# Moving the spatial products and the gated outputs of a gMLP inside the projection blocks of a decoder layer

### Which function is being tuned?

```python
h = x @ W_in                      # columns [q | k | v | u | z], 512 each
u = gelu(h[..., 1536:2048]); z = gelu(h[..., 2048:])
A = dilated_attention(rope(q), rope(k), v)

def _chunked_gmlp(u, z, ln_z_g, ln_z_b, w_s, b_s):
    zn = _layernorm(z, ln_z_g, ln_z_b)
    zc = zn.reshape(b, s // 128, 128, 8, 64)
    mixed = einsum('gij,bcjgd->bcigd', w_s * causal, zc) + transpose(b_s)
    return u * mixed.reshape(b, s, 512)

mix = concat(A, B) @ W_o          # then LN1, conv feed-forward, LN2, embedding gate, LN3
```

### What does the change do?

In a uz block that follows a uz block (uz1 to uz4), the spatial products stood behind each of the four u groups. Now the first stands ahead of the first u group, the second behind the second u group, the third behind the fourth, and the last behind the first z group. In a qkv block the last spatial product moves from behind the last v group to behind the first qk group. VectorE's order for the chunks of uz0 to uz3 becomes: after the four statistics and two affines, the first gated output, the third affine, the second output, the fourth affine, the third and fourth outputs. For uz4 to uz7 it stays: four affines, then the outputs with the rotary steps between them.

```diff
             if what == "uz":
                 x_wait(t8)
+                if chunks[0] is not None:
+                    spatial(chunks[0])
                 for c in range(4):
                     project(("u", t8, c))
-                    if chunks[c] is not None:
-                        spatial(chunks[c])
+                    if c == 1 and chunks[1] is not None:
+                        spatial(chunks[1])
+                    if c == 3 and chunks[2] is not None:
+                        spatial(chunks[2])
                 for c in range(4):
                     project(("z", t8, c))
+                    if c == 0 and chunks[3] is not None:
+                        spatial(chunks[3])
             else:
...
                 project(("v", t8, 3))
-                spatial(chunks[3])
                 for c in range(8):
                     project(("qk", t8, c))
+                    if c == 0:
+                        spatial(chunks[3])
...
             z_stats(i + 2)
             z_affine(i + 1)
             z_stats(i + 3)
+            if t8 < 4:
+                z_out(i)
+                z_affine(i + 2)
+                z_out(i + 1)
+                z_affine(i + 3)
+                z_out(i + 2)
+                z_out(i + 3)
+                continue
             z_affine(i + 2)
             z_affine(i + 3)
             z_out(i)
```

### What does the profiler show before the change?

The page is one execution under the profiler, slowest core; times in us unless marked ns, Lnnn a source line. Parts: engine busy times, 40 slices in busy tenths (PEclk is TensorE's granted clock), DMA queues, the critical chain, the costliest instruction groups (busy, mean ns, idle before and its releaser), DMA issues.

```text
span 1988.0 us, 36659 instructions; the slowest of 8 cores (1969.6 to 1988.0 us)
## 1 busy us (share of the span) xinstructions
PE 1831.1 (92%) x11679; PEld 878.7 (44%) x11848; DVE 1132.1 (57%) x1510; ACT 854.4 (43%) x1544; POOL 225.7 (11%) x473
## 2 busy tenths in 40 slices
PE   4899999898798989999999999999999999999993
PEld 1444444444454444444444444444444444444441
DVE  4753445454344556467557648738728737746735
ACT  3422233334566555245345435525515516525522
POOL 1421201011011000001010110110100100100001
PEclk9999999999799899999999999999999999999997
DMA  8764152564747653656556566575574674674551
GB/s 258 122 109 64 43 117 54 97 107 60 134 72 139 178 185 112 204 166 206 174 190 212 166 215 187 149 249 156 178 270 134 189 257 126 201 225 152 158 177 43
DMA packets 207575, 309.84 MB, mean 156 GB/s; under 512 B 78048, under 2 KB 90592, under 8 KB 205920
## 3 DMA queue, kind: packets, MB, share of 16 engines
q1 hardware_dynamic: 195456, 273.20, 45.0%
q0 software_dynamic: 11104, 32.19, 11.4%
q10 hardware_dynamic: 832, 2.10, 0.4%
HBM read 318.22 MB, written 43.38 MB: 182 GB/s over the span
## 4 chain that ended last, share of the span: by engine, by line
PE 76%; issue 5%; DVE 5%; DMA 5%; ACT 4%; SPq 3%; POOL 0%; DVEq 0%; ACTq 0%; POOLq 0%; another core or an unknown queue 0%
PE ps L678 24%; PE ps L689 14%; PE ps L429 8%; PE ps L610 5%; PE ps L654 5%; PE ps L514 4%; PE ps L425 4%; PE ps L643 2%; PE ps L574 2%; PE ps L554 2%; DMA wog<-tape 2%; SPq L1428 2%; PE ps L534 2%; DMA stage<-xT 1%; PE ps L543 1%
## 5 line engine op out<-in xcount | busy, mean ns | idle before, releaser
L678 PE MATMUL ps<-CC,ring 128*128 128x512 bf16 x2749 | 623.1, 380 | 11.7 <-DVE gT L1233 3.0
L678 PEld LDWEIGHTS ps<-CC,ring 128*128 128x128 bf16 x2816 | 274.3, 98 | 334.2 <-issue 17.5
L689 PE MATMUL ps<-ring,gT 128*128 128x512 bf16 x1378 | 305.9, 379 | 5.0 <-DMA ring<-tape 2.7
L941 ACT ACTIVATE cacc<-cacc 128x512 f32<-128x512 f32 x176 | 110.9, 630 | 306.5 <-DVE cacc L1216 306.5
L1213 DVE SCALAR_TENSOR_TENSOR cacc<-abuf,cwb,cacc 128x512 f32<-128x512 f32 x176 | 131.9, 750 | 143.6 <-ACT cacc L934 143.4
L689 PEld LDWEIGHTS ps<-ring,gT 128*128 128x128 bf16 x1408 | 136.8, 98 | 171.7 <-issue 10.6
L852 ACT ACTIVATE junk<-x,mvr 128x1024 bf16<-128x1024 f32 x96 | 109.5, 1141 | 206.1 <-POOL mvr L1328 206.1
L931 ACT COPY abuf<-ps 128x512 f32<-128x512 f32 x176 | 102.6, 583 | 169.2 <-PE ps L678 169.1
L1233 DVE TENSOR_TENSOR gT<-cacc,ps 128x512 bf16<-128x512 f32 x176 | 120.4, 684 | 72.0 <-ACT cacc L941 69.7
L876 ACT ACTIVATE PT<-ps 128x1024 bf16<-128x1024 f32 (+1 forms) x124 | 122.8, 1012 | 84.1 <-PE ps L514 82.6
L1162 DVE SCALAR_TENSOR_TENSOR x<-x,ps 128x1024 f32<-128x1024 f32 x32 | 37.8, 1219 | 188.4 <-PE ps L689 188.4
(11 more groups left out here) (133 smaller groups left out, 2033.4 us busy)
## 6 DMA issues: line engine op xcount, KB each, us to landing
ring<-tape SPq DMA_DIRECT2D x648, 256.0 KB, 3.8
wog<-tape SPq DMA_DIRECT2D x112, 256.0 KB, 5.4
tape<-wch POOLq DMA_DIRECT2D x84, 256.0 KB, 19.3
x<-x SPq DMA_DIRECT2D x32, 512.0 KB, 4.2
out<-x SPq DMA_DIRECT2D x32, 512.0 KB, 3.8
stage<-xT SPq DMA_DIRECT2D x14, 512.0 KB, 11.6
vscr<-vst SPq DMA_DIRECT2D x32, 128.0 KB, 2.0
VBa<-vscr SPq DMA_DIRECT2D x8, 512.0 KB, 10.1
```

The lines of the kernel that those rows point to most:

```text
L678: ins = pe.matmul(ps[:, 2 * half + f % 2, :], lhsT=ring[m % NR][:, 128 * kc:128 * (kc + 1)], rhs=CC[:, kc, 512 * w:512 * (w + 1)], start=( ...
L689: ins = pe.matmul(ps[:, down_bank(tt) + hf, :], lhsT=gT[:, f, 128 * tt:128 * (tt + 1)], rhs=ring[m % NR][:, 512 * hf:512 * (hf + 1)], star ...
```

### How fast was the old version?

| what | value |
|---|---|
| median of 3 runs | 1993.38 us (1989.9 to 2134.98) |
| profiled execution, time | 1989.52 us |
| profiled execution, span of the slowest core (core 2) | 1988.0 us |
| spans of the other cores | 1969.6 to 1987.0 us |
| TensorE (PE) busy | 1831.1 us, 92% |
| VectorE (DVE) busy | 1132.1 us, 57% |
| ScalarE (ACT) busy | 854.4 us, 43% |
| GpSimd (POOL) busy | 225.7 us, 11% |
| granted TensorE clock, mean by core | 0.968 to 0.976 of full speed |

### What did the forecast say?

The prediction took TensorE as pacer of the projections, stopping only for VectorE. Savings of 4.8 us in qkv and 5.1 us in uz, about 10 us together, took 1993.4 us to 1983 us, range 1975 to 1991.

### Did it help?

Run time went down by 0.61%.

The changed kernel takes 1977.49 us (median of 9 runs) against 1990.54 us for the kernel before (9 runs). The ratio is 0.9939, 95% interval 0.9919 to 0.9959: 12.1 us less by the ratio, between 8.2 and 16.1. In some executions the cores of one die ran at a lower clock, and these (2134.98 and 2047.31 us of the kernel before) are left out of the ratio.

A forecast was written before the change was run, and what follows sets the result against it.

The forecast's parts named there:

- TensorE is the pacer, and its waits for VectorE go: Projections, first 260 us: TensorE sets the pace; its spatial products idle 12.4 us for gated outputs, removable by moving work.
- "only": Where the change acts, TensorE was claimed to stop for VectorE and for no other engine.
- The qkv term: Four qkv blocks: last product goes behind a qk group of some 1.9 us, removing waits of about 1.2 us each: -4.8 us.
- The uz term: Blocks uz2, uz3, uz4: the 2.5 us wait goes, 0.8 us a block is paid back, 5.1 us saved in all.
- The first part of the 0.8 us: Head of a uz block: the first product waits about 0.4 us for the first normalised tile.
- The second part: Last gated output ends after the next block's first z arrives, so statistics and head slip by up to another 0.5 us.
- The row at 78.76 us: Timeline reading: last z group starts at 78.76, its matmuls are issued until 79.6, first normalised tile ready at 79.83.
- the 0.4 us: Forecast wait of the first spatial product at a uz block's head, for the normalised tile ready at 79.83 us.
- the waits of 7.6 us in uz2, uz3 and uz4: Total read from the timeline for three TensorE waits for the first gated output; the other 4.8 us went to qkv.
- The gain reaches the end: The attention follows the projections on TensorE, so about 10 us saved there should shorten the whole kernel: 1993.4 to 1983 us.
- The way to slower: VectorE becomes pacer, heads held 3.5 us instead of 2.5 us, qkv savings meet weights not landed: 1996 us; no separate chance.

### Why was the prediction right, and which of its terms was too small?

The forecast was 1983 us, a gain of about 10 us; the kernel took 1977.49 us, a gain of 12.1 us by the ratio to the kernel before (8.2 to 16.1). That the two gains lie only 2 us apart is in part luck: in the blocks that the change touches the gain was 13.8 us, with one term of the sum 3.6 us too small, and scatter in the rest of the kernel took some of it back.

The main cause of the gain: in the projections TensorE stopped seven times for a gated output on VectorE that frees a PSUM bank for a spatial product, 12.4 us in all by the profile of the slowest core and 12.2 to 12.4 us on the others (three waits of about 2.5 us in uz blocks, four of 1.2 us in qkv blocks). After the change none of these waits is left on any core, and TensorE loses 1.1 us at the heads of three blocks instead (slowest core). The stretch from the end of uz1 to the attention's first score product shrank from 217.2 to 203.5 us, by 13.8 us in the mean of the eight cores.

- The step "TensorE is the pacer, and its waits for VectorE go" was right. With VectorE's order put back alone the uz blocks took 16.52 us in the mean, with the places of the uz products put back alone 16.94 us, with both new 16.06 us (each time but for at most one longer block of 24); before they took 18.16 us where the clock held. So the places on TensorE alone save 1.6 us a block, VectorE's order alone 1.2 us, and both 2.1 us. That TensorE stops "only" for VectorE held on the core that was read (0.2 us for ScalarE there), but not on all: on two other cores it also stood 2.7 and 3.5 us for ScalarE's eviction of a v group. The change left such waits as they were, 0.9 us in the mean of the cores before and 1.0 us after.
- The qkv term, 4.8 us, was right: the four sections with a qkv block became 5.1 us shorter, and with the last spatial product of these blocks put back alone the four waits came back with 4.9 us and the sections were 4.5 us longer.
- The uz term was mis-sized: 5.1 us forecast (2.5 us saved and 0.8 us paid back, three times), 8.7 us measured. Two things make up the difference. First, less is paid back: where the clock held, a block became 2.1 us shorter, so about 0.4 us of the 2.5 us came back and not 0.8. The first part of the 0.8 us is there, since the heads wait 0.3 to 0.5 us for the first normalised tile. The second part, up to 0.5 us for later statistics, is not: the first statistics do start later, as foreseen, but the second statistics still wait for ScalarE (0.26 us in uz3 of core 2, where it was 0.75 us), so the delay falls into time that was idle anyway. Second, the sum had no term for the clock. In the kernel before, 13 of 24 blocks on the eight cores took 19.7 or 19.8 us and not 18.16 us, because the granted clock fell after the wait (0.51 over 3.4 us in one of them). With the wait of the kernel before filled by ten extra matmuls no block took longer than 18.2 us, and the three blocks became 2.6 us shorter. The wait's true price was thus about 3.4 us (2.5 us and, in the mean, 0.9 us of clock: 1.6 us in 13 of 24). Over three blocks the two things give 1.2 and 2.6 us; one block of the changed kernel that was 1.7 us too long takes 0.2 us off in the mean of the cores, which leaves the 3.6 us. The long matmuls stood in the trace of before in the rows behind the wait: four matmuls in 1.83 us in place of 1.04 us (uz4 of core 2).
- Three readings in the forecast are loose, and none moves the sum by more than 0.2 us. The row at 78.76 us is not the start of the last z group but its last four matmuls; the group starts at 77.90. And from 79.6 us to the normalised tile at 79.83 it is 0.2 us; the 0.4 us comes out only with the time from VectorE's end to TensorE's start, for which the forecast gave no row (75.76 to 76.01, 0.25 us, at the head of uz3 in the changed kernel). And the waits of 7.6 us in uz2, uz3 and uz4 hold 0.2 us too much: the last matmul ahead of the wait of uz2 (2.68 us) has no record on core 2, and on most other cores this wait is 2.46 us.
- On TensorE's clock, the Trainium skill, "TensorE: Matmul & The Clock Gate", Part 1, lists two levels for it, 1.2 and 2.4 GHz, and says that activity raises it and idling lets it fall. The traces agree with that in direction, 0.51 behind an unfilled wait and 1.00 behind the filled one; which of the waits the clock falls behind stays open, as it held in 11 of 24.
- "The gain reaches the end" held as far as can be measured. The mean of the cores had 15.1 us at the first score product and 12.2 us at the end. From the first score product on, the code is the same in the kernels before and after and in the four of the experiments, and this remainder took 1697.7 to 1707.6 us in the mean of the cores, so 2.9 us less or more there is scatter. So is the 1.3 us before the end of uz1: in the kernel with only the last spatial product of the qkv blocks put back, which is the same as the changed kernel up to there, that stretch took 58.5 us against 57.4 us.
- The way to slower (VectorE holding each head for 3.5 us, weights not landed) did not occur. The heads waited under 0.5 us in all but one of 24 blocks, and on core 2 no wait for the qk weights is listed. The one, 2.0 us at the head of uz2 on core 0, came from ScalarE: behind casts of x tiles its second eviction of a z group of uz1 ended only 1.0 us before TensorE's last z matmul of that block, where in uz2 of core 2 it ended 2.7 us before.

### What carries over to other kernels?

When an engine waits for a buffer that another engine frees late, look at both orders: here moving the consumer back by one group, or moving the freeing instruction ahead of work that nobody is waiting for yet, each alone saved more than half of what both saved together (1.2 and 1.6 of 2.1 us a block). Price a TensorE wait by its idle time and by the matmuls behind it, since their durations show whether the clock fell. Compare the length of the whole block over all cores before summing up waits.

### What did the runs show of the hardware that was not expected?

- A wait of about 2.5 us was followed by a lower granted clock in 13 of 24 blocks and by none in the other 11, in the same code. The wait's length did not decide it: it was 2.46 to 2.48 us in both kinds (2.68 us is listed in uz2 of cores 2 and 4, where the record of the matmul ahead of the wait is missing). In uz4 of core 2 (19.8 us) this cost 1.6 us more than the wait itself (18.16 us where the clock held). The qkv blocks, with waits of 1.2 us, were longer than without them by 1.2 to 1.4 us only, so no such cost shows there.
- The length of a qkv section varies from core to core and from run to run in the same code: with the uz products put back qkv1 with uz6 took 41.5 us on four cores and 49.1 us on another. ScalarE's eviction of a v group held TensorE there, up to 4.5 us at a time; that eviction reuses a buffer whose store must have ended. The change neither made nor removed this: the kernel before has it too (2.7 and 3.5 us on two cores).
